# Quarters of a gather step and a fifth weight slot in a two-layer hybrid trunk with a top-16 expert layer, fp32, on one Trainium2 core

**Trace summary.** The page is one execution under the profiler, slowest core; times in us unless marked ns, Lnnn a source line. Parts: engine busy times, 40 slices in busy tenths (PEclk is TensorE's granted clock), DMA queues, the critical chain, the costliest instruction groups (busy, mean ns, idle before and its releaser), DMA issues.

```text
span 2578.7 us, 21970 instructions
## 1 busy us (share of the span) xinstructions
PE 2166.1 (84%) x6968; PEld 1227.3 (48%) x6968; DVE 1441.0 (56%) x3577; ACT 660.7 (26%) x1526; POOL 1321.9 (51%) x1385
## 2 busy tenths in 40 slices
PE   7999878889877888868789998898888788876885
PEld 4667664444333343334456586654443333432443
DVE  1337345656666767856214373555657666776651
ACT  3233322221222322232132322212222232222222
POOL 1103135667676777756201121456767767777560
PEclk9988989999988899889889989899999889998997
DMA  6320069999999999999363202699999999999892
GB/s 204 101 81 22 21 247 367 364 401 401 413 416 376 410 391 404 419 336 368 144 183 115 68 20 66 264 365 386 397 406 412 419 376 397 394 419 420 322 374 91
DMA packets 258741, 759.33 MB, mean 294 GB/s; under 512 B 26908, under 2 KB 89300, under 8 KB 258620
## 3 DMA queue, kind: packets, MB, share of 16 engines
q0 software_dynamic: 188480, 686.97, 68.0%
q1 hardware_dynamic: 70140, 70.88, 8.5%
HBM read 749.04 MB, written 8.72 MB: 294 GB/s over the span
## 4 chain that ended last, share of the span: by engine, by line
PE 56%; DVE 17%; issue 9%; POOL 7%; ACT 6%; DMA 5%; SPq 0%; DVEq 0%; ACTq 0%; POOLq 0%; PEldq 0%
PE ps L1535 54%; DVE arena L1195 8%; DMA arena<-in_peer_u_dram,idx_u 3%; POOL arena L681 3%; POOL arena L675 3%; ACT L1015 1%; DMA wring<-in_w_peer_q_dram 1%; ACT arena L1023 1%; PE ps L1551 1%; ACT gelu L1015 1%; ACT aT L1038 0%; DVE arena L1163 0%; DVE arena L1169 0%; DVE pick L1173 0%; DVE wgt L1203 0%
## 5 line engine op out<-in xcount | busy, mean ns | idle before, releaser
L1535 PE MATMUL ps<-arena 128*128 128x512 f32 (+5 forms) x3736 | 1406.4, 536 | 272.3 <-ACT arena L1023 249.7
L1535 PEld LDWEIGHTS ps<-arena 128*128 128x128 f32 (+3 forms) x3736 | 667.8, 204 | 991.7 <-issue 940.2
L1195 DVE CUSTOM_DVE_ANT_0 arena<-arena,ps 128x1024 f32<-128x1024 f32 x640 | 759.5, 1217 | 211.2 <-DMA arena<-in_peer_u_dram,idx_u 206.0
L681 POOL DMA_INDIRECT arena<-in_peer_v_dram,idx_u x640 | 606.0, 947 | 362.8 <-PE ps L1535 241.7
L675 POOL DMA_INDIRECT arena<-in_peer_u_dram,idx_u x640 | 611.3, 955 | 257.6 <-issue 184.9
L1535 PE MATMUL ps<-aT,wring 128*128 128x320 f32 (+2 forms) x1344 | 365.7, 433 | 20.8 <-DMA wring<-in_w_peer_q_dram 11.4
L1535 PEld LDWEIGHTS ps<-aT,wring 128*128 128x128 f32 x1344 | 255.6, 198 | 130.1 <-issue 26.7
L1535 PE MATMUL ps<-wring,aT 128*128 128x256 f32 (+1 forms) x960 | 225.0, 390 | 1.2 <-PE ps L1535 1.2
L1535 PEld LDWEIGHTS ps<-wring,aT 128*128 128x128 f32 (+1 forms) x960 | 178.4, 190 | 49.3 <-issue 22.7
L1023 ACT ACTIVATE arena<-ident,wgt 128x128 f32<-128x128 f32 x512 | 156.4, 387 | 14.1 <-DVE wgt L1203 14.1
L1203 DVE TENSOR_TENSOR wgt<-gelu,gate 128x8 f32<-128x8 f32 x80 | 13.5, 169 | 258.8 <-ACT gelu L1015 258.8
(11 more groups left out here) (292 smaller groups left out, 1460.5 us busy)
## 6 DMA issues: line engine op xcount, KB each, us to landing
wring<-in_w_in_dram SPq DMA_DIRECT2D x28, 1024.0 KB, 5.3
wring<-in_w_peer_q_dram SPq DMA_DIRECT2D x16, 1024.0 KB, 12.4
arena<-in_peer_u_dram,idx_u POOLq DMA_INDIRECT x640, 6.6
arena<-in_peer_v_dram,idx_u POOLq DMA_INDIRECT x640, 6.3
wring<-in_w_out_dram SPq DMA_DIRECT2D x8, 1024.0 KB, 4.9
wring<-in_w_ple_gate_dram SPq DMA_DIRECT2D x8, 1024.0 KB, 15.6
arena<-in_state_gdn_dram POOLq DMA_DIRECT2D x2, 2048.0 KB, 15.6
out_dram<-arena POOLq DMA_DIRECT2D x2, 2048.0 KB, 11.5
```

Source lines behind the costliest of these rows:

```text
L681: pool.indirect_dma_start(vrow[:, r, :], None, v_l, bass.IndirectOffsetOnAxis(ap=at, axis=0)).then_inc(v_loaded[r], 16)
L1195: dve.tensor_tensor_reduce(out=urow[:, r, :], in0=urow[:, r, :], in1=x_bank, scale=1.0, scalar=0.0, op0=ALU.mult, op1=ALU.add, accum_out=h ...
L1535: return pe.matmul(out, lhsT, rhs, start=start, stop=stop, skip_group_check=True)
```

**Timings so far.**

| | us |
|---|---|
| median of 3 runs | 2572.93 (2572.19 to 2582.16) |
| the profiled execution's own time | 2580.15 |
| its span | 2578.7 |
| PE busy | 2166.1 (84%) |
| POOL busy | 1321.9 (51%) |
| DVE busy | 1441.0 (56%) |
| ACT busy | 660.7 (26%) |

**Reference program.**

```python
def _peer(a, w_pq, sub_keys, u_tab, v_tab):        # 8 heads, 16 of 16384 experts for each
    q = (xb @ w_pq)
    s = jnp.einsum('thcd,hcnd->thcn', q, keys)
    sv, si = lax.top_k(s, PEER_TOPK)
    cand = sv[:, :, 0, :, None] + sv[:, :, 1, None, :]
    cv, ci = lax.top_k(cand.reshape(...), PEER_TOPK)
    idx = jnp.take_along_axis(cand_idx.reshape(...), ci, axis=-1)
    gate = jax.nn.softmax(cv, axis=-1)
    u = jnp.take(u_tab, idx, axis=0)
    hid = jax.nn.gelu(jnp.einsum('td,thkd->thk', xb, u), approximate=False)
    vv = jnp.take(v_tab, idx, axis=0)
    return jnp.einsum('thk,thkd->td', gate * hid, vv)

for i in range(DEPTH):
    h = h + mixer(rmsnorm(h, norm_mix[i]), ...)
    h = h + _peer(rmsnorm(h, norm_ffn[i]), ...)
    gate = sigmoid(rmsnorm(h, norm_ple[i]) @ w_ple_gate[i] + b_ple_gate[i])
    h = h + gate * (p[i] @ w_ple_proj[i])
```

**Patch.** The gather phase is cut into 80 quarters of four experts (`NQUAD`) in place of 40 halves of eight. POOL issues four U, four V, and so on. The arrays keep 8 slots. Gelu, weights and diagonals come by fours. `pick_experts` is cut into four parts of two pieces each; one part goes with each quarter, the first piece ahead of the weights and the second behind, and the indices are ready six quarters ahead (`idx_u` and its companions have three copies instead of two). A head's query product comes in four pieces of four products, one behind every two V rows, and each unit of the embedding in two pieces; its norm is spread over quarters. Two heads (1 and 2) are multiplied and scored ahead of the first V row, not one; head 0 for tiles 1 and 2 comes last, in step 5, and its block of weights is loaded a second time for that. The copy `s_cur` goes, and ACT makes `ncv` (a negation) instead of DVE. The ring has five slots; the bias row shares the memory of `gain_row` and is loaded once that is no longer needed.

```diff
-RING = 4
+RING = 5
...
-    blocks += [(w_peer_q, WCOLS * n) for n in range(w_peer_q.shape[2] // WCOLS)]
+    blocks += [(w_peer_q, WCOLS * n) for n in (0, 1, 2, 3, 4, 5, 6, 7, 0)]
...
-        bias_row = sb("bias_row", [1, D])
+        bias_row = gain_row[0:1, :]
...
+        HEADS = [1, 2, 3, 4, 5, 6, 7, 0]
+        pe_beside, act_beside, dve_beside = {}, {}, {}
+        for n_, hd_ in enumerate(HEADS[2:]):
+            a_ = 4 * n_
+            for c_ in range(2):
+                pe_beside[a_ + c_, 0] = [("query", hd_, c_, 0)]
+                pe_beside[a_ + c_, 1] = [("query", hd_, c_, 1)]
+                act_beside.setdefault(a_ + c_ + 2, []).append(("query", hd_, c_))
+            pe_beside[a_ + 3, 1] = [("score", hd_)]
+            act_beside.setdefault(a_ + 5, []).append(("score", hd_))
+        for i_ in range(2):
+            b_ = PER_TILE * (i_ + 1)
+            dve_beside[b_] = [("add", i_)]
+            act_beside[b_ + 1] = [("square", i_)]
+            dve_beside[b_ + 2] = [("mean", i_)]
+            act_beside[b_ + 2] = [("root", i_)]
+            dve_beside[b_ + 3] = [("scale", i_)]
+            pe_beside[b_ + 3, 1] = [("turn", i_)]
+            act_beside[b_ + 5] = [("turn", i_)]
...
                 def load_block(n):
                     t, c = blocks[n]
-                    if n >= RING:
+                    if n >= B_PQ + RING:
+                        sp.wait_ge(q_mm, 1 + 2 * (n - RING - B_PQ))
+                    elif n >= RING:
                         sp.wait_ge(block_used, n - RING + 1)
...
+                for q4 in range(NQUAD):
+                    step = q4 // 4
+                    if q4 % 4 == 0:
                         pool.wait_ge(idx_ready, step + 1)
+                    for n in range(Q4 * q4, Q4 * q4 + Q4):
+                        at = idx_u[:, step % 3, n % TOPK:n % TOPK + 1]
+                        pool.wait_ge(u_free, n + 1)
+                        pool.indirect_dma_start(
+                            urow[:, n % G, :], None, u_l,
+                            bass.IndirectOffsetOnAxis(ap=at, axis=0)).then_inc(u_loaded[n % G], 16)
...
+                for part in range(2):
+                    pick_part(1, part, False, picks)
+                    pick_part(1, part, True, picks)
+                for q4 in range(NQUAD):
+                    step, part = (q4 + 6) // 4, (q4 + 2) % 4
+                    dots(q4)
+                    if step < NSTEP:
+                        pick_part(step, part, False, picks)
+                    weigh(q4)
+                    if step < NSTEP:
+                        pick_part(step, part, True, picks)
...
-                queries(1)
-                score(1)
+                for hd in HEADS[:2]:
+                    for c in range(2):
+                        query(hd, c, 0)
+                        query(hd, c, 1)
+                    score(hd)
...
+                for q4 in range(NQUAD):
...
+                    for part in range(2):
+                        add_rows(Q4 * q4 + 2 * part)
+                        for what, *of_ in pe_beside.get((q4, part), ()):
```

More of the change, by code:

```diff
@@ L936, in softmax @@
                     act.wait_ge(cv_ready, step + 1)
+                    own.after(act.activation(ncv[:, 0:1], cv[:, 0:1], ACT.Copy, scale=-1.0))
+                    own.settle()
                     act.activation(gexp[:, :], cv[:, :], ACT.Exp, bias=ncv[:, 0:1],
@@ L979, in _, with query @@
                     tile_T(i)
-                def queries(hd):
+                def query(hd, c):
                     t0 = P if hd == 0 else 0
[L983 to L987, removed]
+                    act.wait_ge(q_mm, 1 + 2 * POS[hd] + c + 1)
+                    act.activation(qT[:, c, t0:NT], ps[:, 6 + c, t0:NT], ACT.Copy)
+                    act.activation(qT[:, c, NT:], ps[:, 6 + c, SEQ:NT], ACT.Copy
+                                   ).then_inc(q_out, 1)
                 def score(hd):
@@ L1000, in between @@
[L1000 to L1005, removed]
-                queries(1)
-                score(1)
-                def weights(step, par_, half, unit):
-                    c = slice(half * G, half * G + G)
-                    done = step * TOPK + half * G
-                    act.wait_ge(u_free, done + 2 * G)
-                    act.activation(gelu[:, par_, c], hid[:, par_, c], ACT.Gelu
-                                   ).then_inc(gelu_ready, 1)
-                    if half == 1 and step + 1 in (HP, 2 * HP):
-                        gather_operand((step + 1) // HP)
-                    act.wait_ge(wgt_ready, step * 2 + half + 1)
-                    for r in range(G):
-                        act.wait_ge(v_free, done + r + 1)
-                        k = half * G + r
-                        act.activation(diag[:, r, :], unit[:, :], ACT.Copy,
-                                       scale=wgt[:, par_, k:k + 1]).then_inc(diag_ready, 1)
@@ new lines, in dots @@
+            def dots(q4):
+                step = q4 // 4
+                if q4 % PER_TILE == 0:
+                    dve.wait_ge(x_ready, q4 // PER_TILE + 1)
+                for n in range(Q4 * q4, Q4 * q4 + Q4):
+                    k = n % TOPK
+                    dve.wait_ge(u_loaded[n % G], (n // G + 1) * 16)
+                    dve.tensor_tensor_reduce(
+                        out=urow[:, n % G, :], in0=urow[:, n % G, :], in1=x_bank, scale=1.0,
+                        scalar=0.0, op0=ALU.mult, op1=ALU.add,
+                        accum_out=hid[:, step % 3, k:k + 1]).then_inc(u_free, 1)
@@ L1225, in _ @@
             with dve.Fori(0, DEPTH) as layer:
[L1226 removed]
+                own, picks = Steps(dve, dve_step), Steps(dve, pick_step)
                 dve.wait_ge(first_T, 1)
@@ L2014, in project, with add_rows @@
                            w_proj[:, k, WCOLS * m:WCOLS * (m + 1)], k == 0, k == KP - 1)
-                def bias(i, m):
-                    mm(gate_of(i, m), ones[0:1, :], bias_row[:, WCOLS * m:WCOLS * (m + 1)],
-                       True, False)
-                def add_rows(step, tile, half):
-                    for r in range(G):
-                        pe.wait_ge(v_loaded[r], (step * 2 + half + 1) * 16)
-                        pe.wait_ge(diag_ready, step * TOPK + half * G + r + 1)
+                def add_rows(first):
+                    tile = first // (TOPK * HP)
+                    for n in (first, first + 1):
+                        pe.wait_ge(v_loaded[n % G], (n // G + 1) * 16)
+                        pe.wait_ge(diag_ready, n + 1)
@@ L2042, in _ @@
                         for m in range(4):
                             project(2, m)
+                turn(2)
+                for m in range(4):
+                    embed(2, m, 0)
+                    embed(2, m, 1)
                 meet(pe, layer)
```

458 lines of the change are left out of this document (250 added, 208 removed).

**Effect.** New time over old: 0.9831, so faster.

Measured side by side on one chip, the changed kernel takes **2529.54 us** (median of 8 runs, 2524.51 to 2533.31), the kernel before 2572.56 (8 runs): ratio 0.9831, 95% interval 0.981 to 0.9853, so 43 us or 1.7% less. The forecast was 2490, within 2452 to 2548: the direction and the range hold, and half of the gain is missing. The profiled execution has a span of 2525.2 us and a mean granted clock of 0.934.

What follows compares the result with a forecast made beforehand. POOL's gather pace of 1.246 us was taken as the bound, with transfers having nothing to spare. Per layer 35.0 + 4.3 + 2 = 41.3 us saved, 82.6 for both: 2572.9 - 82.6 = 2490 us, range 2452 to 2548.

Steps and rivals of the forecast that it cites:

- start, lost slots: Start of each layer's gather phase: gathers wait for scores and a second head's product; 28 us lost, bounds 15 and 40.
- weights and small waits: Gather phase: about seven weight blocks take 17 us from the gathers; small waits, hand-overs of `x_bank` included, 10 us.
- first to last gather: Each layer's gather phase: 796.2 + 28 + 17 + 10 = 851.2 us, 35.0 less than 886.2.
- ahead of the first gather (slot): Before each gather phase: a fifth weight slot ends PE's wait for `w_peer_q`; 4.3 us earlier, bounds 0 and 5.7.
- last gather to tile 2's sum: End of each phase: PE has four late rows behind the last gather, not eight; 2 us off, between 0 and 5.
- the first term of the sum: Each layer's gather phase: 639 intervals between gathers at POOL's pace of 1.246 us, 796.2 us.
- The finer pieces: Gather phase, quarters for halves: PE-caused waits in the middle of tile 0 go, all but the weights' 17 us.
- the slack: Gather phase: a round of about 15 us against two quarters of 10.0 us each leaves about 5 us.
- the rival that gave 2456: Gather phase: only POOL's pace limits, weight blocks ride free and the 17 us go; 2456 us, chance 0.12.
- The rival of the exposed hand-overs: Gather steps: four hand-overs from dots to PE are each exposed; 2588 us; 0.06 for any slower result.
- Tile 0 at TensorE's pace: Tile 0: PE's work still sets the pace, six projection steps keep 5 us each; 2516 us, chance 0.16.
- only tiles 1 and 2 gain: Gather phase: tile 0 stays at PE's pace and the start costs 40 us; 2540 us, chance 0.08.

Runs made afterwards that it cites:

- The experiment: Changed kernel with only head 1 multiplied and scored ahead of the V rows, head 2 and the next in pieces beside quarters 0 to 2: 2545.54 us.

**Why the prediction was half right.**

Each term, against the kernel with 192 unused bytes, whose row buffers begin at a multiple of 256 as those that the prediction's rows came from, and against the changed kernel itself:

| per layer | forecast | 192 unused bytes | changed kernel |
|---|---|---|---|
| start, lost slots | 28 | 29 | 29 |
| weights and small waits | 17 + 10 | 20 | 20, and 20 more by the rate |
| first to last gather | 851.2 | 845.3, 844.8 | 865.1, 866.0 |
| ahead of the first gather (slot) | -4.3 | -6.1 | -6.1 |
| last gather to tile 2's sum | -2 | +2.7, +2.8 | +4.3, +0.8 |

Start: 20 and 29 gathers, one of them on the border, are 48 in 88.8 us, so 88.8 - 48 x 1.246 = 29. The second line is the phase less 796.2 and 29.

- **The step that failed is the first term of the sum**: "639 x 1.246 = 796.2 us", with 420 GB/s taken as something that the change could not touch. I counted the bytes that move and looked at every engine's order, but not at where the buffers come to lie, although the diff adds a third copy to five arrays ahead of `arena`. Those 320 bytes move the rows from a multiple of 256 to 64 past one (the other two changes are multiples of 256), and this costs some 20 us in each layer's phase, 42 us in all.
- **The finer pieces** did what was said, once the rate is there: with four slots the phases are 37 and 39 us shorter than before, where 35.0 were forecast, and 41 with the fifth. The norm's hole has closed: the windows of tiles 1 and 2 have 33 to 36 gathers each up to the last but one, where one had 25. The landing of 6.3 us, on which the slack was worked out, did not last: it is 11.4 us even at 420 GB/s, since POOL is now ahead of the transfers, and with it the round is as long as two quarters. It cost nothing that shows, as the transfers are the limit there. The weights were taken as 17 us of transfers' time; with the small waits they are 20 in place of 27. So blocks are not free, and the rival that gave 2456 did not come; no slice of any run's page is over 420 GB/s.
- **The start** came as worked out, both gaps to within a microsecond. The experiment shows that the gap ahead of the ninth V gather is PE's work, as argued, and that moving it in this way is no gain.
- **The fifth slot** was undersized: 16 to 17 us in the changed kernel where 8.6 were forecast. I took 4.3 of the 5.71 us wait and nothing in the phase; 5.6 and 4.4 ahead of the two phases and 3 to 4 in each were measured. In the kernel before it gave 11.
- **The tail** had the wrong sign: PE's last V rows take 7.10 us in place of 13.97, but they start 10.3 us behind the last gather (at 1220.00 in the changed kernel) where they started 0.9 ahead of it, since the last U gathers land later.
- The rival of the exposed hand-overs (2588) is out: V's waits for PE fell. "Tile 0 at TensorE's pace" (2516) and "only tiles 1 and 2 gain" (2540) lie near the measured time, but by another mechanism: behind the first two, the windows of tile 0 show a DMA share of 1.03, so there too the transfers are full, not PE. The upper part of the range stood for those two, so that it holds 2529.54 is luck.

For the sum: phases 41.2, slot 6.1, tail -2.8, so 44.5 a layer, 89 in all; 2578.7 - 89 = 2489.7, and the span of the kernel with 192 unused bytes is 2489.9. The changed kernel: 20.8 + 6.1 - 2.5, twice, are 49, and the 5 us of the granted clock in the mixer give 54; the spans differ by 53.5.

What stays open: why the loss is the same at 64, 128 and 192 past. Starts in steps of 64 bytes were tried, none between them, and all of `arena`, with U's and V's rows, always moved together. The ring of weight blocks, `wring`, begins at 53376, 128 past a multiple of 256, in every version; whether its blocks would gain by another start was not tried.

**What to carry over.**

When a change adds or resizes any buffer, work out where the buffers behind it come to lie, above all the target of the largest stream, and take the places from the built program, not from a sum of sizes; a few unused bytes are the cheapest experiment there is, and here they were worth as much as the whole rework. The version that beats both kernels is the changed one with 192 unused bytes ahead of `arena`: 2488 us, 3.3% under the kernel before. If the peaks of a rate fall, not only its mean, look for what touches every transfer, not for a wait; and a longer landing behind a full queue is a symptom.

**What the runs showed of the hardware.**

- Gathers of 128 rows of 4096 bytes move 420 GB/s where the rows begin at a multiple of 256 bytes in their partition, and 409 or 410 where they begin 64, 128 or 192 past it (two and four versions of the changed kernel that differ in nothing else; the kernel before goes the same way).
- With the transfers at their limit, a landing grows with the slots that POOL may fill: 7.0 us with six of each table, 13.4 with eight, at 409 GB/s at best both times; and the time still favours eight by 27 us.
